# A reordered loop over the experts of a mixture, with the last product of the activation on GpSimd

### What does this kernel compute?

```python
def moe(x, w_router, b_router, w_up, b_up, w_down, b_down):
    B, T, D = x.shape
    xf = x.reshape(-1, D)
    n = xf.shape[0]
    logits = (xf @ w_router + b_router).astype(jnp.float32)
    top_v, top_i = lax.top_k(logits, TOP_K)
    w = jax.nn.softmax(top_v, axis=-1)
    flat_e = top_i.reshape(-1)
    order = jnp.argsort(flat_e)
    sorted_e = flat_e[order]
    tok = order // TOP_K
    sizes = jnp.bincount(flat_e, length=N_EXPERTS).astype(jnp.int32)
    xs = xf[tok]
    h = lax.ragged_dot(xs, w_up, sizes) + b_up[sorted_e]
    g, lin = jnp.split(h, 2, axis=-1)
    g = jnp.minimum(g, SWIGLU_LIMIT)
    lin = jnp.clip(lin, -SWIGLU_LIMIT, SWIGLU_LIMIT)
    act = g * jax.nn.sigmoid(SWIGLU_ALPHA * g) * (lin + 1.0)
    y = lax.ragged_dot(act, w_down, sizes) + b_down[sorted_e]
    y = y * w.reshape(-1)[order][:, None].astype(y.dtype)
    return jax.ops.segment_sum(y, tok, num_segments=n).reshape(B, T, D)
```

### What does the change do?

The loop is pipelined over items: in one turn TensorE does the eight up units of item i, and between and behind them turns and multiplies the activation of item i-1 with its four down units. An up unit is now 128 whole rows of the up matrix (8 KB each, one DMA), which feed all four banks of the up product. The last product of the activation (linear part times sigmoid) is done by GpSimd instead of VectorE. The bias is kept in two float32r parts instead of three bf16 parts, begins the accumulation instead of ending it, and is loaded by GpSimd's queue. Item 0 has a beginning of its own ahead of the loop, and the last item an end behind it. The blank blocks, 31 instead of those that are left over, are written by GpSimd during the attention projections of the first block. In the diff the lines taken out are mostly left out, as they stand above.

```diff
@@ -1262,10 +1272,8 @@
                     dve.tensor_tensor(rows[:, t, :], rows[:, t, :], gain[:, :], ALU.mult).then_inc(s["gained"], 1)
 
                 link(dve.tensor_copy(parts[:, 0, :], bu[:, :]))
-                link(dve.tensor_tensor(br1[:, :], bu[:, :], parts[:, 0, :], ALU.subtract))
-                link(dve.tensor_copy(parts[:, 1, :], br1[:, :]))
-                link(dve.tensor_tensor(br2[:, :], br1[:, :], parts[:, 1, :], ALU.subtract))
-                dve.tensor_copy(parts[:, 2, :], br2[:, :]).then_inc(s["parts_ready"], 1)
+                dve.tensor_tensor(parts[:, 1, :], bu[:, :], parts[:, 0, :].bitcast(F32), ALU.subtract)\
+                   .then_inc(s["parts_ready"], 1)
                 dve.wait_ge(s["pool_link"], 6)
                 link(dve.tensor_copy(iota[:, :], iota_i[:, :]))
...
+
+                if meanwhile:
+                    @block.gpsimd
+                    def _(pool):
+                        meanwhile(pool)
 
...
         xh, xl, ah, al = (hT[n % 2][:, :, (n // 2) * P:(n // 2 + 1) * P] for n in range(4))
-        biasb, ones3 = tb("bias_row_parts", [3, 2 * D], BF16), tb("ones_three", [3, P], BF16)
+        biasb, ones_f = tb("bias_row_parts", [2, 2 * D], F32R), tb("ones_two_plain", [2, P])
+        ones2 = tb("ones_two", [2, P], F32R)
...
+        nth = lambda i, u: u if i is None else UNITS * i + (u - SPLIT) if not isinstance(i, After) else \
+            UNITS * i.last + (UNITS - SPLIT + u)
+        raw_at = lambda i, u: u % RAW if i is None else (u + 2) % RAW
...
+            def items(eng, first, body):
                 n = eng.value_load(total[0:1, 0:1], min_val=1, max_val=ITEMS)
...
+                with eng.Fori(first, ITEMS) as i:
                     with eng.If(i < n):
                         body(i)
...
                     eng.nop()
...
+                return eng.value_load(total[0:1, 1:2], min_val=0, max_val=ITEMS - 1)
             @block.sync
             def _(sp):
+                def load(i, u, e, down):
+                    if i is not None or u >= RAW:
+                        held(sp, None, s["split_ready"], nth(i, u) - (RAW - 1))
+                    r = raw_at(i, u)
+                    if down is None:
+                        sp.dma_start(raw[r], w_up[bass.ds(e * D + u * P, P), :]).then_inc(raw_loaded[r], 16)
+                    else:
+                        src = w_down[bass.ds(e * D + down * 2 * P, 2 * P), :].rearrange("(k q) n -> q k n", q=P)
+                        sp.dma_start(raw[r].rearrange("p (k n) -> p k n", k=2), src).then_inc(raw_loaded[r], 16)
                 def body(i):
                     e = sp.value_load(work[0:1, bass.ds(i, 1)], min_val=0, max_val=EXPERTS - 1)
...
+                    before = sp.value_load(work[0:1, bass.ds(i - 1, 1)], min_val=0, max_val=EXPERTS - 1)
+                    for u in range(8):
+                        load(i, u, e, None)
+                    for u in range(8, UNITS):
+                        load(i, u, before, u - 8)
+                sp.wait_ge(s["counted"], 1)
+                e0 = sp.value_load(work[0:1, 0:1], min_val=0, max_val=EXPERTS - 1)
+                for u in range(8):
+                    load(None, u, e0, None)
+                last = items(sp, 1, body)
+                e = sp.value_load(work[0:1, bass.ds(last, 1)], min_val=0, max_val=EXPERTS - 1)
+                for u in range(4):
+                    load(After(last), u, e, u)
             @block.gpsimd
             def _(pool):
...
+                pool.sem_inc(s["y_written"], 16)
                 pool.sem_inc(s["counted"], 1)
...
                                             bass.IndirectOffsetOnAxis(ap=index[:, 0:1], axis=0)).then_inc(s["gathered"], 16)
+                def bias(i):
+                    e = pool.value_load(work[0:1, bass.ds(i, 1)], min_val=0, max_val=EXPERTS - 1)
+                    pool.dma_start(biasb[:, :], bias_rows[bass.ds(e * 2, 2), :]).then_inc(s["bias_loaded"], 16)
+                def activated(i):
+                    for c in range(2):
+                        cols = slice(c * 512, (c + 1) * 512)
+                        held(pool, carrier, s["gated"], 2 * i + c + 1)
+                        held(pool, carrier, s["sigmoid_ready"], 2 * i + c + 1)
+                        pool.tensor_tensor(at[:, cols], ls[:, cols], sg[:, cols], ALU.mult).then_inc(s["act_ready"], 1)
                 def body(i):
                     held(pool, carrier, s["xg_turned"], i + 1)
                     gather(i + 1)
+                    activated(i - 1)
+                    held(pool, carrier, s["bias_used"], i + 1)
+                    bias(i + 1)
+                bias(0)
                 gather(0)
...
+                pool.wait_ge(s["xg_turned"], 1)
+                gather(1)
+                pool.wait_ge(s["bias_used"], 1)
+                bias(1)
+                last = items(pool, 1, body)
+                activated(last)
             @block.tensor
             def _(pe):
                 def three(bk, xs, k, ws, first, last):
                     (h, l), (wh, wl) = xs, ws
                     pe.matmul(bk, h[:, k, :], wh, start=first, stop=False)
                     pe.matmul(bk, h[:, k, :], wl, start=False, stop=False)
@@ -1419,174 +1449,216 @@
                 def turn_rows(i):
                     held(pe, None, s["gathered"], 16 * i + 16)
                     for k in range(KT):
...
+                        mm = pe.transpose(bank[6 + k // 4][:, (k % 4) * P:(k % 4 + 1) * P], xg[:, k * P:(k + 1) * P], ident[:, :])
                     mm.then_inc(s["xg_turned"], 1)
...
+                def turn_act(i):
+                    for c in range(2):
+                        held(pe, None, s["act_ready"], 2 * i + c + 1)
+                        for k in range(4):
+                            mm = pe.transpose(bank[6 + c][:, k * P:(k + 1) * P], at[:, (4 * c + k) * P:(4 * c + k + 1) * P], ident[:, :])
+                        mm.then_inc(s["act_turned"], 1)
+                def bias(i):
+                    held(pe, None, s["bias_loaded"], 16 * i + 16)
+                    for h in range(4):
+                        mm = pe.matmul(bank[h][:, :], ones2[:, :], biasb[:, h * 512:(h + 1) * 512], start=True, stop=False)
+                    mm.then_inc(s["bias_used"], 1)
+                def up(i, u):
+                    held(pe, None, s["split_ready"], nth(i, u) + 1)
+                    for h in range(4):
+                        at_ = slice(h * 512, (h + 1) * 512)
+                        mm = three(bank[h][:, :], (xh, xl), u, (uh[:, u % SPLIT, at_], ul[:, u % SPLIT, at_]), False, u == 7)
+                    mm.then_inc(s["unit_used"], 1)
+                def down(i, u, d):
+                    held(pe, None, s["split_ready"], nth(i, u) + 1)
                     for k in range(2):
                         for h in range(2):
                             at_ = slice(k * 1024 + h * 512, k * 1024 + (h + 1) * 512)
...
+                            kk = 2 * d + k
+                            mm = three(bank[4 + h][:, :], (ah, al), kk, (uh[:, u % SPLIT, at_], ul[:, u % SPLIT, at_]),
+                                       kk == 0, kk == KT - 1)
                     mm.then_inc(s["unit_used"], 1)
...
                 def body(i):
                     held(pe, None, s["xg_ready"], 2 * i + 2)
...
+                    held(pe, None, s["linear_taken"], 2 * i)
+                    bias(i)
+                    up(i, 0)
+                    up(i, 1)
+                    turn_act(i - 1)
+                    for u in range(2, 6):
+                        up(i, u)
+                    held(pe, None, s["actT_ready"], 2 * i)
                     turn_rows(i + 1)
...
+                    up(i, 6)
+                    up(i, 7)
+                    held(pe, None, s["y_kept"], 2 * i)
+                    for u in range(8, UNITS):
+                        down(i, u, u - 8)
                 pe.wait_ge(s["ones"], 1)
...
+                pe.wait_ge(s["counted"], 1)
                 turn_rows(0)
...
+                pe.wait_ge(s["xg_ready"], 2)
+                bias(0)
+                for u in range(6):
+                    up(None, u)
+                turn_rows(1)
+                up(None, 6)
+                up(None, 7)
+                last = items(pe, 1, body)
+                held(pe, None, s["xg_ready"], 2 * last + 4)
+                turn_act(last)
+                held(pe, None, s["actT_ready"], 2 * last + 2)
+                held(pe, None, s["y_kept"], 2 * last + 2)
+                for u in range(4):
+                    down(After(last), u, u)
             @block.vector
             def _(dve):
...
                 link = Link(dve, s["dve_link"])
+                link(dve.memset(ones_f[:, :], 1.0))
+                dve.tensor_copy(ones2[:, :], ones_f[:, :]).then_inc(s["ones"], 1)
+                dve.memset(zero_cols[:, :], 0.0).then_inc(s["ones"], 1)
                 def low(i, u):
...
+                    held(dve, None, s["high_ready"], nth(i, u) + 1)
```

(161 more changed lines are left out.)

134 lines of the change are left out of this document (16 added, 118 removed).

### Where does the old version spend its time?

How to read it: one execution, slowest core, us unless ns; L and a number is a source line. 1 busy time by engine, 2 the same in 40 slices (tenths; PEclk the granted TensorE clock), 3 DMA queues, 4 the chain that set the end, 5 groups by cost and what they waited for, 6 DMA issues and landing times. The chain is left out here.

```text
span 3512.7 us, 40204 instructions
## 1 busy us (share of the span) xinstructions
PE 3022.6 (86%) x12711; PEld 2354.4 (67%) x12711; DVE 1960.7 (56%) x2163; ACT 1615.2 (46%) x1820; POOL 130.6 (4%) x137
## 2 busy tenths in 40 slices
PE   6759687988789889699977399999999999999947
PEld 5548344777678768578766377777777777777725
DVE  2442443223323332333344389889898888898853
ACT  2322322321322222233352277777777777777722
POOL 0000000000000000000000200000000000000010
PEclk9979665999999999655587599999999999999968
DMA  4112000222222222300011399999999999999970
GB/s 152 60 48 96 0 0 0 72 96 72 72 76 100 88 72 61 50 1 0 0 49 40 116 357 340 359 362 349 346 361 358 341 354 353 355 343 359 357 283 24
DMA packets 282912, 607.94 MB, mean 173 GB/s; under 512 B 22391, under 2 KB 47625, under 8 KB 282778
## 3 DMA queue, kind: packets, MB, share of 16 engines
q1 hardware_dynamic: 266778, 554.53, 43.2%
q0 software_dynamic: 9152, 27.30, 2.3%
q10 hardware_dynamic: 6912, 25.17, 1.8%
HBM read 575.54 MB, written 31.36 MB: 173 GB/s over the span
## 5 line engine op out<-in xcount | busy, mean ns | idle before, releaser
L1415 PE MATMUL bank<-unit_high,hT_high 128*128 128x512 f32 x1680 | 681.3, 406 | 49.7 <-DVE hT_low L1497 42.8
L1486 DVE TENSOR_TENSOR unit_low<-weight_ring,unit_high 128x2048 fp32r<-128x2048 f32 x280 | 632.2, 2288 | 137.8 <-ACT unit_high L1532 137.8
L1417 PE MATMUL bank<-unit_high,hT_low 128*128 128x512 f32 x1680 | 666.6, 397 | 0.0
L1416 PE MATMUL bank<-unit_low,hT_high 128*128 128x512 f32 x1680 | 666.2, 397 | 0.0
L172 DVE TENSOR_TENSOR split_low<-weight_ring,split_high 128x2048 fp32r<-128x2048 f32 (+1 forms) x92 | 208.1, 2270 | 674.7 <-ACT split_high L169 674.7
L1532 ACT ACTIVATE unit_high<-weight_ring 128x2048 fp32r<-128x2048 f32 x280 | 520.4, 1907 | 89.5 <-DMA weight_ring<-in_w_up 79.5
L169 ACT ACTIVATE split_high<-weight_ring 128x2048 fp32r<-128x2048 f32 (+1 forms) x92 | 173.7, 1897 | 709.9 <-PE bank L152 678.7
L1415 PEld LDWEIGHTS bank<-unit_high,hT_high 128*128 128x128 f32 x1680 | 316.5, 188 | 160.7 <-DVE unit_low L1486 61.1
L1417 PEld LDWEIGHTS bank<-unit_high,hT_low 128*128 128x128 f32 x1680 | 317.0, 189 | 77.1
L1416 PEld LDWEIGHTS bank<-unit_low,hT_high 128*128 128x128 f32 x1680 | 317.3, 189 | 70.4
L1486 DVE TENSOR_TENSOR unit_low<-raw_units,unit_high 128x2048 fp32r<-128x2048 f32 x140 | 317.3, 2287 | 2.0 <-ACT unit_high L1532 1.3
(11 more groups left out here) (398 smaller groups left out, 4180.2 us busy)
## 6 DMA issues: line engine op xcount, KB each, us to landing
weight_ring<-in_w_up SPq DMA_DIRECT2D x420, 512.0 KB, 7.6
raw_units<-in_w_up SPq DMA_DIRECT2D x140, 512.0 KB, 9.2
weight_ring<-in_w_down SPq DMA_DIRECT2D x140, 512.0 KB, 9.9
raw_units<-in_w_down SPq DMA_DIRECT2D x140, 512.0 KB, 10.3
weight_ring<-in_w_in SPq DMA_DIRECT2D x36, 1024.0 KB, 7.2
expert_out<-expert_rows ACTq DMA_DIRECT2D x36, 512.0 KB, 6.7
weight_ring<-in_w_up SPq DMA_DIRECT2D x16, 1024.0 KB, 6.3
weight_ring<-in_w_down SPq DMA_DIRECT2D x16, 1024.0 KB, 6.3
```

The lines of the kernel that those rows point to most:

```text
L1415: pe.matmul(bk, h[:, k, :], wh, start=first, stop=False)
L1416: pe.matmul(bk, h[:, k, :], wl, start=False, stop=False)
L1417: return pe.matmul(bk, l[:, k, :], wh, start=False, stop=last)
L1486: dve.tensor_tensor(ul[:, u % SPLIT, :], raw[u % RAW], uh[:, u % SPLIT, :].bitcast(F32), ALU.subtract)\
```

### How long did it take before?

| what | value |
|---|---|
| time, median of 3 runs | 3525.67 us (3520.16 to 3527.14) |
| span of the profiled execution | 3512.7 us |
| mean granted TensorE clock | 0.870 |
| TensorE matmul busy over the span | 86% |
| VectorE, ScalarE, GpSimd busy | 56%, 46%, 4% |
| HBM read and written | 575.54 MB, 31.36 MB |
| expert loop in the trace | about 1989 to 3373 us |
| blank blocks written at its end | 12, issued from 3356.19 on; ScalarE's next work at 3373.16 |
| unit of weights: split on ScalarE, on VectorE | 1907 ns, 2288 ns |

### What did the forecast say?

TensorE (share near 97%) and DMA (0.94) were taken as near their limits. 35 us saved in the loop, less 4 and 2 outside it, made about 30 us faster: 3495 us, range 3468 to 3518.

### Faster or slower?

Run time went down by 1.6%.

| | before | after |
|---|---|---|
| time, median | 3526.4 us (3520.16 to 3538.34) | 3467.45 us (3465.49 to 3484.91) |
| ratio after to before | | 0.9838, 95% interval 0.9808 to 0.9868 |
| span of the profiled execution | 3512.7 us | 3467.8 us |
| mean granted TensorE clock | 0.870 | 0.864 |
| one turn of the expert loop | 38.63 us | 36.80 us |

The change made the kernel 1.6% faster, some 57 us. The turn is the mean distance between GpSimd's successive loads of an item's token numbers, 30 turns of before and 31 of after between 2100 and 3300 us.

What follows compares the result with a forecast made beforehand.

Steps and rivals of the forecast that it cites:

- The forecast for an item: Expert loop, 35 items: TensorE's time per item falls from 38.6 to 37.6 us, 1.0 less, 35 us in all.
- 2.4 (transposes): Expert loop, TensorE: an item's 16 transposes take about 2.4 us, before and after the change.
- 1.0 (bias): Expert loop, TensorE: after the change the four bias matmuls are like the products and take about 1.0 us an item.
- 0.5 (turn of the loop and leftover waits): Expert loop, TensorE after the change: 0.5 us an item allowed for the loop's turn and remaining waits.
- 1.6 (bias): Expert loop before: bias with its changes of type, read from "issue" waits, takes 1.6 us an item.
- 1.2 (wait): Expert loop before: TensorE's wait for the turned activation and rows, 1.2 us an item, hidden by the reordering.
- The forecast that DMA can follow: Expert loop: DMA needs 36.3 us an item at full share, and SyncE no longer stands 9.2 us for the bias.
- The forecast that GpSimd's product has time to spare: Expert loop: even at three times VectorE's 0.69 us, both halves end long before TensorE's 5.6 and 11.3 us of prior work.
- The named way to the other side: Expert loop: DMA no faster, GpSimd stretches VectorE's subtractions, item stays 38.6 us, about 3537 us; chance of slower 0.08.
- 4 us forecast for the end: Outside the loop: last item's activation exposed, about 10 us, against some 6 us saved by writing blank rows early.
- 2 us for the early writes: Attention projections: 16 MB of early blank-row writes may cost 0 to 5 us, entered in the sum as 2.

### Why was the prediction right on the direction and half right on the size?

**The cause.** The kernel became 1.6% faster because TensorE no longer waits inside a turn of the expert loop: 36.80 us instead of 38.63, 62 us over 34 turns. Of the 1.83 us, 1.6 are the wait in the commonest turn and 0.14 the cheaper bias; the rest is turns longer than that one. Two things had held the old turn, one behind the other. The first is how little of TensorE's work stood behind the transposes of the activation and of the next item's rows. Two chains leave that place. The one that splits the activation was covered by the rows' own transposes only (0.9 us); the one in which ScalarE and VectorE come back to split the next item's first unit was covered by two units (5.6 us). In the new order four up units (11.2 us) cover the activation's chain, and all four down units the rows'. With all else of the change kept and the activation's cover cut to one unit, the turn went back to 38.96 us and the time to 1.0036 of the kernel before. The second is that SyncE stood for the bias load before it issued the next weights, 9.2 us an item. In the old order cutting both chains gave 37.77 us, lifting the stand alone 38.45, and both together 36.85. There neither suffices and together they give the whole, and the change does both. The new order with the bias left on SyncE's queue was not run, so how much hangs on that half in the new order is open.

**The forecast for an item: 1.2 us of wait go and the bias gets cheaper, 1.0 us less an item, 35 us in all.** Right in kind, too small: 1.83 us an item, 62 us in all. The term that was mis-sized is what stays on TensorE beside the 144 products, forecast as 2.4 (transposes) + 1.0 (bias) + 0.5 (turn of the loop and leftover waits) = 3.9 us. It measured 1.75 + 1.32 + 0 = 3.07 us. The turn of the loop costs TensorE nothing that shows, and the bias was put too low by 0.3 us. The transposes were put too high by 0.65 us, which a sum could have shown: for the item before, 2.4 (transposes) + 1.6 (bias) + 1.2 (wait) make 5.2, where 4.9 were to be explained. The item before was taken as measured and the item after as the sum of its parts, so the surplus went off the gain. The wait itself was read from its row as 1.2 us where gap less work gives 1.6. The 1.6 for the bias was its "issue" waits alone; by the gaps two groups of bias matmuls cost 1.46 us before and one group 1.32 after. Whether the 0.14 us comes from one group instead of two or from the type no run separates; the "issue" on either side of a group is 0.37 and 0.42 us with bf16 and 0.37 and 0.36 with float32r.

**The forecast that DMA can follow, as at full share it needs 36.3 us an item.** Right: 371 GB/s at a share of 0.96. With the pieces of the kernel before the share is 1.00 and the turn still 36.80 us, so it was close. That SyncE "no longer stands" was named only as what lets DMA follow; with the chains cut in the old order it was half of the gain, though worth only 0.18 us a turn alone.

**The forecast that GpSimd's product has time to spare and nobody waits for VectorE.** Right for the time, and the measured cost is worse than assumed: 2.4 us for a half instead of VectorE's 0.69, and the subtractions beside it went from 2.288 to 2.42 and 2.56 us, 8 x 0.13 + 4 x 0.27 = 2.1 us an item, more than the 1.4 us taken from VectorE. With the product back on VectorE and the new order kept, the turn is 36.80 us and the time 0.985 of the kernel before, against 0.9838: the same. With the product on GpSimd and the old order kept, the kernel is 2.6% slower. So the part of the change that names GpSimd brought nothing, and only the new order makes it harmless.

**The named way to the other side: DMA can't go faster and GpSimd stretches VectorE's subtractions, so that the item stays at 38.6 us.** Its second half came about as told, its first did not: DMA went from 356 to 371 GB/s. VectorE at 95% busy still left TensorE without a wait. The time named for this case, about 3537 us, doesn't come out of its terms either: the kernel before and the 4 + 2 us of end and early writes make 3532.

**Outside the loop, 4 us forecast for the end and 2 us for the early writes.** The end costs about 5 us. The beginning costs 6.7 us that the forecast didn't have: the first split comes 100.3 us behind the router's load instead of 93.6. GpSimd sends the first bias ahead of the token numbers, SyncE sends six units of weights beside them, and GpSimd waits 6.6 us for the token numbers where it waited 2.0; from the gather's issue to the first transpose 9.2 us pass instead of 6.6. Which of the two makes the difference was not tested. The early writes cost nothing that can be seen: the projections beside them took 134.3 us (134.7 before), with DMA at full share for 40 us. From the start of these projections to the end of the attention behind them, the profiled execution takes 7 us longer (466 us, 459 before). That can't be laid to the change: six kernels with the code of before in this part took from 450 to 479 us, and the stretch from 380 to 650 us shows granted clocks from 0.55 to 0.70.

The median, 3467.45 us, lies half a microsecond below the lower end of the forecast range (3468 to 3518), and the gain is about twice the 30 us of the forecast: by the one term above, with the 5 to 7 us each of beginning and end against it.

### What carries over to other kernels?

Behind a result that another engine has to bring back, put as much independent work of the limiting engine as the whole chain takes, and count every chain that leaves that place: with the longest removed, the next may show at the same size and the time not move. A queue's stand that costs nothing today can be the next limit once the turn is shorter, so try such edits together as well as singly. An engine at 90% that is not the limit needs no relief, and giving a piece of its work to an engine that takes turns with it can leave it busier: here VectorE was at 92% with the product and at 95% without it.

### What did the hardware show that was not expected?

GpSimd's product of 128x512 f32 and VectorE's subtraction of two SBUF tensors do not run beside each other. Alone, the product took 1.29 us. Under one subtraction it took 3.05 us, ending 1.1 us behind it. In the changed kernel the two products took 4.77 us, and the subtraction beside the first went from 2.28 to 3.38 us; one waits for the other:

```profile
2605.03 4.77 POOL L1424 TENSOR_TENSOR activated<-linear_part,gate_sigmoid 128x512 f32<-128x512 f32 x2 [7.99 <-DVE linear_part L1563]
2605.27 3.38 DVE L1529 TENSOR_TENSOR unit_low<-weight_ring,unit_high 128x2048 fp32r<-128x2048 f32 x1
```

In the new order with the activation turned late the first product began at 2599.64 us, was shut out behind five subtractions in a row and took 12.49 us, while each of them kept its 2.28 us. The first of the five:

```profile
2599.88 2.28 DVE L1528 TENSOR_TENSOR unit_low<-weight_ring,unit_high 128x2048 fp32r<-128x2048 f32 x1
```

The Trainium skill, SBUF — State Buffer, section "Who interferes with whom", says that a VectorE instruction with two SBUF inputs contends with a GpSimd instruction that reads SBUF. It says too that the ports they share are an exclusive lock. The 3.05, 3.38 and 12.49 us agree with both. The same section says that issue order decides who blocks. The two traces don't bear that out: in both GpSimd's product began 0.24 us ahead of VectorE's next subtraction, under the end of the same two operations on the linear part, and in the first the subtraction was delayed and in the second the product. What decides it stays open.
